# The in-projection in another order, with all low parts of its weights on VectorE

## What was changed

The a_gate tile 2 is multiplied before the a_val tile 1 (ORDER), so that tiles 0 and 2 come first. GLU and the prompt's 31-tap convolution run one channel group after the other, the first as soon as tiles 0 and 2 are there. All 24 low parts are on DVE, at new places in its order: those of tiles 11 and 12 before the recurrence's first wait and right behind its scans. The adaLN groups of layer 0 move to other positions, and the first ones use a second buffer (ADA_BUF). The b and a columns are turned one tile earlier, and POOL makes the first diagonal earlier.

```diff
@@ -96,7 +96,8 @@
 
 
 AG = 4
-ADA_POS = ((0, 1, 3, 5, 6, 8, 10, 11, 13, 15, 16, 18), (0, 2, 5, 7, 10, 12, 15, 17))
+ADA_POS = ((0, 1, 2, 3, 4, 6, 8, 10, 12, 14, 16, 18), (0, 2, 5, 7, 10, 12, 15, 17))
+ADA_BUF = (0, 1, 0, 1) + (0, 1, 0, 1) + (0,) * 16
 ADA_FIRST = L * M_ADA // AG - sum(len(p) for p in ADA_POS)
 ADA0 = (ADA_FIRST, ADA_FIRST + len(ADA_POS[0]))
 ADA_BATCH = (0,) + ADA0 + (L * M_ADA // AG,)
@@ -115,8 +116,9 @@
         FILL[_s, _l], TILE[_s, _l] = _f, _t
         _f += _nf
         _t += _nt
-DVE_LOW = (0, 1, 2, 6, 7, 8, 9, 10, 11, 12, 13, 14, 15, 20, 21, 22, 23)
-POOL_LOW = (3, 4, 5, 16, 17, 18, 19)
+ORDER = (0, 2, 1, 3) + tuple(range(4, M_CONV))
+DVE_LOW = tuple(range(M_IN))
+POOL_LOW = ()
 LATE = -(-20 * CW // P) * P
 FFN_HIGH, FFN_LOW = M_IN, len(DVE_LOW)
 IN_HIGH, IN_LOW = (0, M_IN + 2 * G3), (0, len(DVE_LOW) + 2 * G3)
@@ -360,10 +362,8 @@
 
         def wait_ada(eng, g):
 
-            if g < ADA_FIRST:
-                eng.wait_ge(ada_in[g % 2], 16 * AG * (g // 2 + 1))
-            else:
-                eng.wait_ge(ada_in[0], 16 * AG * (g + 1 - ADA_FIRST // 2))
+            b = ADA_BUF[g]
+            eng.wait_ge(ada_in[b], 16 * AG * ADA_BUF[0:g + 1].count(b))
 
 
         @block.sync
@@ -391,22 +391,25 @@
                         ada_load(g * AG, g % 2, g - 1 if g > 1 else None)
                         if g % 2 == 1:
                             for i in (g - 1, g):
-                                w_load(io["w_in"][0, i], 0, i, None)
+                                w_load(io["w_in"][0, ORDER[i]], 0, i, None)
                 else:
                     for i in range(RING):
-                        w_load(io["w_in"][l, i], f0, i, f0 + i - RING + 1)
+                        w_load(io["w_in"][l, ORDER[i]], f0, i, f0 + i - RING + 1)
                     for k in range(KD):
                         sp.wait_ge(S["x_ready"], X_DONE[2 * l] - 2 * (KD - 1 - k))
                         sp.dma_start(x_d[:, k, :], xT[:, k, :]).then_inc(S["x_parked"] if k < KD - 2 else S["x_parked_last"], 16)
                     sp.wait_ge(S["out_states"], 16 * 7 * l)
 
                 ada_load(AG * ADA0[l], 0, ADA0[l] - (1 if l == 0 else 0))
-                g = ADA0[l] + 1
+                if l == 0:
+                    ada_load(AG * (ADA0[l] + 1), 1, ADA0[l])
                 for p in range(M_CONV):
                     w_load(io["w_in"][l, p + RING], f0, p + RING, f0 + p + 1)
-                    if p in ADA_POS[l][:-1]:
-                        ada_load(AG * g, 0, g)
-                        g += 1
+                    if p in ADA_POS[l]:
+                        g = ADA0[l] + ADA_POS[l].index(p)
+                        after = [i for i in range(g + 1, ADA_BATCH[2 + l]) if ADA_BUF[i] == ADA_BUF[g]]
+                        if after:
+                            ada_load(AG * after[0], ADA_BUF[g], g + 1)
                 for s in range(RING):
                     w_load(io["w_out"][l, s], FILL["out", l], s, FILL["out", l] + s - RING + 1)
                 sp.wait_ge(S["w_used"], FILL["z", l] + M_Z)
@@ -515,7 +518,7 @@
         def beside(pe, l, p):
 
             mm = pe.matmul
-            if p == 1:
+            if p == 0:
                 pe.wait_ge(S["ab_rows"], l + 2)
                 mm(PB[6][:, 0:4 * 8].rearrange("p (q c) -> p q c", q=AG), RS[:, 0:P], quads[:, :, 0:8], start=True, stop=True)
                 mm(PB[6][0:TS, 32:40], RS[0:Q, P:P + TS], ident[0:Q, 0:8], start=True, stop=True).then_inc(S["ab_k"], 1)
@@ -1170,7 +1173,7 @@
                         pending = None
                     if p in ADA_POS[l]:
                         wait_ada(pe, g)
-                        ada_mms(pe, 0, ROW[0])
+                        ada_mms(pe, ADA_BUF[g], ROW[0])
                         pending = g
                         g += 1
                     beside(pe, l, p)
@@ -1239,11 +1242,7 @@
         def beside_act(act, l, p):
 
             fn = act.activation
-            if p == 0:
-                act.wait_ge(S["ab_k"], (2 * KD + 1) * l + 2 * KD)
-                fn(RS[:, 0:P], PB[5][:, 0:P], ACT.Copy)
-                fn(RS[0:Q, P:P + TS], PB[5][0:Q, P:P + TS], ACT.Copy).then_inc(S["ab_rows"], 1)
-            if p == 2:
+            if p == 1:
                 act.wait_ge(S["ab_gates"], l + 1)
                 fn(SM[:, 1, :], SM[:, 0, :], ACT.Exp).then_inc(S["small_exp"], 1)
                 fn(SM[:, 11, :].rearrange("p (n h) -> p n h", h=H), ABt[:, :, 0:H], ACT.Tanh, scale=0.5).then_inc(S["small_exp"], 1)
@@ -1783,13 +1782,16 @@
                     normed_rows(2 * l)
 
                 f0 = FILL["in", l]
+                act.wait_ge(S["ab_k"], (2 * KD + 1) * l + 2 * KD)
+                fn(RS[:, 0:P], PB[5][:, 0:P], ACT.Copy)
+                fn(RS[0:Q, P:P + TS], PB[5][0:Q, P:P + TS], ACT.Copy).then_inc(S["ab_rows"], 1)
                 act.wait_ge(S["pads_ready"], 3 * l + 1)
                 g = ADA0[l]
                 for p in range(M_CONV):
                     act.wait_ge(S["w_used"], f0 + p + 1)
                     if p == QKV + 8:
                         act.wait_ge(S["lru_new"], l + 1)
-                    tile_out(p, PM[p % 2], PS[p % 2], p % 2, l)
+                    tile_out(ORDER[p], PM[p % 2], PS[p % 2], p % 2, l)
                     in_high(l, p + 3)
                     if p in ADA_POS[l]:
                         row_out(g % 2, g + 1, ROW[0])
@@ -1867,12 +1869,20 @@
                         rest[c] = sample_tap(XL[:, c, :], pj[:, LRU_X + c, SO:CW], WQ, w, k, rest[c], S["conv_l"], bias)
                         main[c] = prompt_tap(XL[:, c, :], pj[:, LRU_X + c, :], WQ, w, k, main[c], S["conv_l"], bias)
 
-            def conv_a(first, last, main):
+            def conv_a(c, first, last, mark):
+                o = PC["conv_a_w"][0] + c * WA
                 for k in range(first, last):
-                    for c in range(2):
-                        o = PC["conv_a_w"][0] + c * WA
-                        main[c] = prompt_tap(XA[:, c, :], UA[:, c, :], WA, PA[:, l, o:o + WA], k, main[c], S["conv_a"], par("conv_a_b", l, c))
-                return main
+                    mark = prompt_tap(XA[:, c, :], UA[:, c, :], WA, PA[:, l, o:o + WA], k, mark, S["conv_a"], par("conv_a_b", l, c))
+                return mark
+
+            def glu(c):
+                for b in range(2):
+                    dve.wait_ge(free_s[b], t0 // 2 + c + 1)
+                sv = lambda ap: ap.rearrange("p (b c) -> p b c", c=WQ - 1 + NS)[:, :, WQ - 1:]
+                dve.scalar_tensor_tensor(UA[:, c, WA - 1:AO], pj[:, A_GATE + c, WQ - 1:SO], 1.0, pj[:, A_VAL + c, WQ - 1:SO], ALU.add, ALU.mult).then_inc(S["glu_ready"], 1)
+                us = UA[:, c, AO:CA].rearrange("p (b c) -> p b c", c=WA - 1 + NS)[:, :, WA - 1:]
+                dve.scalar_tensor_tensor(us, sv(pj[:, A_GATE + c, SO:CW]), 1.0, sv(pj[:, A_VAL + c, SO:CW]), ALU.add, ALU.mult).then_inc(S["glu_ready"], 1)
+                dve.wait_ge(S["glu_ready"], 4 * l + 2 * (c + 1))
 
             def conv_q(i):
                 dve.wait_ge(free_s[i % 2], (t0 + QKV + i) // 2 + 1)
@@ -1882,6 +1892,7 @@
                     rest = sample_tap(QC[:, i, :], pj[:, QKV + i, SO:CW], WQ - 1, PA[:, l, o:o + WQ], k - 1, rest, S["conv_q"])
                     main = prompt_tap(QC[:, i, :], pj[:, QKV + i, :], WQ - 1, PA[:, l, o:o + WQ], k - 1, main, S["conv_q"])
 
+            in_low(dve, l, 3)
             dve.wait_ge(S["ab_k"], (2 * KD + 1) * (l + 1))
             then(dve.tensor_copy(ABt[:, 0:4, :], PB[6][:, 0:32].rearrange("p (n c) -> p n c", c=8)))
             then(dve.tensor_copy(ABt[0:TS, 4, :], PB[6][0:TS, 32:40]))
@@ -1891,6 +1902,9 @@
             then(dve.tensor_tensor(v3(10), ABt[:, :, H:2 * H], b3(par("dt_bias", l, 0, H)), ALU.add))
             dve.scalar_tensor_tensor(sm(0), sm(10), -1.0, sm(10), ALU.mult, ALU.min).then_inc(S["ab_gates"], 1)
             then(dve.tensor_scalar(sm(10), sm(10), 0.0, None, ALU.max))
+            glu(0)
+            in_low(dve, l, 4)
+            mark = conv_a(0, 0, 8, None)
             dve.wait_ge(S["small_exp"], 9 * l + 3)
             log1p_steps(sm(3), sm(1), sm(13), sm(14), sm(10))
             then(dve.tensor_tensor(v3(3), v3(3), b3(SM[:, 12, 0:H]), ALU.mult))
@@ -1899,15 +1913,10 @@
             dve.tensor_tensor(GSEL[:], SM[0:TS, 3, 16:20].unsqueeze(1).broadcast_to([TS, NB, H]),
                               bm.unsqueeze(2).broadcast_to([TS, NB, H]), ALU.mult).then_inc(S["small_ready"], 1)
 
-            for c in range(2):
-                dve.wait_ge(free_s[c], t0 // 2 + 2)
-                sv = lambda ap: ap.rearrange("p (b c) -> p b c", c=WQ - 1 + NS)[:, :, WQ - 1:]
-                dve.scalar_tensor_tensor(UA[:, c, WA - 1:AO], pj[:, A_GATE + c, WQ - 1:SO], 1.0, pj[:, A_VAL + c, WQ - 1:SO], ALU.add, ALU.mult).then_inc(S["glu_ready"], 1)
-                us = UA[:, c, AO:CA].rearrange("p (b c) -> p b c", c=WA - 1 + NS)[:, :, WA - 1:]
```

(42 more changed lines are left out.)

## What the kernel has to compute

```python
mod = (c_act @ p['w_ada'][l] + p['b_ada'][l])[:, None, :]          # 1024 x 6144
sh1, sc1, g1, sh2, sc2, g2 = jnp.split(mod, 6, axis=-1)
h = rmsnorm(x, p['norm1'][l]) * (1 + sc1) + sh1
proj = h @ p['w_in'][l]
a_val, a_gate, qkv, z, b_raw, a_raw, lru_x, lru_g = jnp.split(proj, ...)
u = a_val * jax.nn.sigmoid(a_gate)
u, new_conv_a = causal_dwconv(u, s_conv_a, p['conv_a_w'][l])         # 31 taps, 256 channels
qkv_c, new_qkv = causal_dwconv(qkv, s_qkv, p['conv_qkv_w'][l])       # 4 taps, 1536 channels
g = -jnp.exp(p['gdn_a_log'][l]) * jax.nn.softplus(a_raw + p['gdn_dt_bias'][l])
xc, new_conv_lru = causal_dwconv(lru_x, s_conv_lru, p['conv_lru_w'][l])
hs, new_lru = rg_lru(xc + p['conv_lru_b'][l], s_lru, ...)            # gates, scan over time
y_c = rmsnorm(hs * jax.nn.gelu(lru_g), p['lru_norm'][l])
```

## The kernel as it stood

| | |
|---|---|
| time, median of 3 runs | 2027.04 us (2026.76 to 2037.53) |
| the profiled execution: time, span | 2029.57 us, 2027.8 us |
| PE matmul busy | 1810.6 us (89%) |
| DVE busy | 980.6 us (48%) |
| ACT busy | 793.1 us (39%) |
| POOL busy | 370.9 us (18%) |
| chain that ended last | PE 79%, DVE 10%, ACT 4%, DMA 3%, issue 2%, POOL 1% |

### Profiler output for the unedited kernel

The page is one execution under the profiler, slowest core; times in us unless marked ns, Lnnn a source line. Parts: engine busy times, 40 slices in busy tenths (PEclk is TensorE's granted clock), DMA queues, the critical chain, the costliest instruction groups (busy, mean ns, idle before and its releaser), DMA issues.

```text
span 2027.8 us, 39123 instructions
## 1 busy us (share of the span) xinstructions
PE 1810.6 (89%) x15536; PEld 1642.6 (81%) x15536; DVE 980.6 (48%) x1875; ACT 793.1 (39%) x1645; POOL 370.9 (18%) x488
## 2 busy tenths in 40 slices
PE   4898987899999999998888889964999999999983
PEld 3788876878999999997887778743899898899772
DVE  4298543625333233334886344143726717628335
ACT  3435653514222122233446444033526517527332
POOL 2188320211000000013883221101000000000001
PEclk9899997799999999999989986976999999999996
DMA  8354531043555455525342301107679679779663
GB/s 316 125 188 168 182 98 59 2 151 118 167 170 159 127 165 170 173 83 184 136 151 95 128 9 48 42 2 275 190 243 335 208 251 317 224 267 313 205 228 126
DMA packets 89174, 334.61 MB, mean 165 GB/s; under 512 B 10722, under 2 KB 11330, under 8 KB 87458
## 3 DMA queue, kind: packets, MB, share of 16 engines
q1 hardware_dynamic: 80930, 301.21, 45.1%
q0 software_dynamic: 5120, 20.43, 2.8%
q10 hardware_dynamic: 2944, 10.49, 1.5%
HBM read 280.26 MB, written 51.81 MB: 164 GB/s over the span
## 4 chain that ended last, share of the span: by engine, by line
PE 79%; DVE 10%; ACT 4%; DMA 3%; issue 2%; POOL 1%; SPq 1%; DVEq 0%; ACTq 0%; POOLq 0%
PE PB L862 14%; PE PB L864 13%; PE PB L863 13%; PE PB L1056 8%; PE PB L1053 7%; PE PB L1054 3%; PE PB L1104 2%; PE PB L1103 2%; PE PB L489 1%; PE PB L737 1%; PE PB L1194 1%; DVE XA L1840 1%; PE PB L753 1%; PE PB L1117 1%; DVE QC L1840 1%
## 5 line engine op out<-in xcount | busy, mean ns | idle before, releaser
L864 PE MATMUL PB<-IH,WLO 128*128 128x288 f32 x768 | 232.3, 302 | 0.0
L1053 PE MATMUL PB<-XX,UH 128*128 128x512 f32 (+3 forms) x704 | 213.2, 370 | 1.5 <-DVEq L2274 1.5
L862 PE MATMUL PB<-HH,VH 128*128 128x288 f32 x704 | 210.5, 299 | 2.0 <-DVE HL L2431 2.0
L863 PE MATMUL PB<-HL,VH 128*128 128x288 f32 x704 | 209.0, 297 | 0.0
L864 PE MATMUL PB<-HH,VL 128*128 128x288 f32 x704 | 208.3, 296 | 0.0
L1054 PE MATMUL PB<-XX,UL 128*128 128x256 f32 (+3 forms) x704 | 181.5, 258 | 0.0
L864 PEld LDWEIGHTS PB<-IH,WLO 128*128 128x128 f32 x768 | 150.9, 196 | 0.0
L1053 PEld LDWEIGHTS PB<-XX,UH 128*128 128x128 f32 x704 | 132.8, 189 | 12.4 <-DVEq L2274 1.9
L2259 DVE TENSOR_TENSOR UL<-ring,UH 128x1024 fp32r<-128x1024 f32 x88 | 107.0, 1224 | 67.6 <-ACT UH L1561 66.2
L862 PEld LDWEIGHTS PB<-HH,VH 128*128 128x128 f32 x704 | 133.1, 189 | 2.5 <-issue 2.2
L1054 PEld LDWEIGHTS PB<-XX,UL 128*128 128x128 f32 x704 | 134.6, 191 | 0.1
(11 more groups left out here) (523 smaller groups left out, 4460.6 us busy)
## 6 DMA issues: line engine op xcount, KB each, us to landing
SS<-in_w_ada SPq DMA_DIRECT2D x88, 512.0 KB, 6.1
ring<-in_moe_gu SPq DMA_DIRECT2D x88, 512.0 KB, 4.7
RX<-in_moe_gu SPq DMA_DIRECT2D x88, 512.0 KB, 4.6
ring<-in_w_in SPq DMA_DIRECT2D x48, 512.0 KB, 3.7
RX<-in_moe_dn SPq DMA_DIRECT2D x44, 512.0 KB, 4.5
ring<-in_moe_dn SPq DMA_DIRECT2D x44, 512.0 KB, 4.6
ring<-in_ffn_gu SPq DMA_DIRECT2D x41, 512.0 KB, 4.3
moe_in<-CO SPq DMA_DIRECT2D x30, 512.0 KB, 5.4
```

The source lines that it names most:

```text
L862: pe.matmul(out, a[0], b[0], start=first, stop=False)
L863: pe.matmul(out, a[0], b[1], start=False, stop=False)
L864: return pe.matmul(out, a[1], b[0], start=False, stop=last)
L1053: mm(PB[b][:, 0:2 * c], UH[:, s, cols], wide_x(p)[:, k, :], start=(k == 0), stop=False)
```

## Timing with the edit

The edit saved 2.5% of the run time.

The changed kernel took 1979.88 us (median of 4 runs, 1977.15 to 1981.17) beside 2029.4 us of the kernel before (median of 4, 2026.76 to 2037.53): 49.5 us less, ratio 0.9748 with a 95% interval of 0.9716 to 0.9779. The forecast was 2008 us with a range of 1997 to 2022 us. The direction was right and the gain was over twice the forecast.

The account below looks back on a forecast made before the run. PE was taken as nearly full, losing only a few waits. Gains of 8 + 11 + 2 = 21 us, less about 2 for new small waits, gave 2027 - 19 = 2008 us, 8 times in 10 between 1997 and 2022 us.

Parts of the forecast that it names:

- GpSimd's first diagonal: In the chain of each layer, POOL's first diagonal of 1.06 us goes off it: 1 us a layer, 2 us in all.
- The move of seven low parts a layer off GpSimd: DVE takes seven low parts a layer at 1.22 us, 8.5 us; starting some 14 us sooner, it should fit them in.
- The low parts of tiles 11 and 12: Around the recurrence in DVE's order, in both layers: moving them gains 11 of 15.4 us of PE's waits.
- The adaLN weights: In layer 0 PE waits 10.3 us for them, 7.8 at one group; a second buffer gains 8 us.
- The later groups following each other more densely: In layer 0's adaLN loads: the reason why only 8 of the 10.3 us wait were counted as gained.
- The new order of the tiles: With tiles 0 and 2 first, DVE's taps, begun at 960 us, can start some 14 us sooner, making room for extra work.
- The other side: DVE, full in this stretch, has no room: 14 low parts add 17 us, no gains, 2044 us; chance of slower 0.08.

## Review

### Why the forecast was right in direction and too small

The forecast was 19 us off 2027 us; 49.5 us came off. TensorE ran nearly full there, and its waits were the thing to count; that much held. Three steps of the sum failed. GpSimd's first diagonal (a matrix that the delta rule's first product takes) was priced at its own 1.06 us in place of TensorE's wait for it, 6.9 us. The move of seven low parts a layer off GpSimd was put at nothing, and without it the kernel took 14.6 us more. And no term held the slower clock behind a long wait. The main cause of the measured gain is that TensorE lost three kinds of long waits and the slow stretches behind them: for low parts 15.4 us before and none after, for GpSimd's first diagonal 13.7 and 4.0 us, for adaLN weights 18.6 and 9.8 us. That is 33.9 us of waiting. In the in-projection and its end nearly the same matmuls also took 12.0 us less busy time, since long waits were followed by work at a lower clock (in one place 0.50 of full speed for 6.1 us behind a wait of 7.0 us). The earlier convolution on GpSimd and the low parts taken off it are what let these gains last to the end of the stretch: without both, the other three moves gave 22.2 us.

- **The low parts of tiles 11 and 12: right, counted too small.** 11 us were counted of 15.4, because the rest was expected to come back at the layer norm and the q convolutions. It did not come back. With these two low parts put back behind the recurrence the kernel took 1997.9 us, 18.0 us more: 12.5 us of waiting and, in the two stretches where it lies, 3.7 us more busy time at a lower clock (0.94 and 0.91 in place of 1.00 and 0.96). The term left out the clock.
- **The adaLN weights: right, counted too small.** 8 us were counted of a 10.3 us wait. With the old places and the single buffer the kernel took 1992.0 us, 12.1 us more, and layer 0's stretch from the first tiles to the gates was 65.9 us again at a clock of 0.92, where the changed kernel has 1.00. The later groups following each other more densely cost nothing: the wait left between 50 and 245 us is 0.6 us. What the places and the buffer do apart was not run.
- **GpSimd's first diagonal: the wrong number was read.** "1.06 us in the chain, 1 us a layer" is the time of the instruction. TensorE's wait for it was 6.8 and 6.9 us, because the diagonal stood in GpSimd's order behind the last state copy and four transfer issues. With it put back there the kernel took 1992.0 us, 12.1 us more, not 2. The wait is in the trace of the kernel before and ends at 269.8 and 1118.0 us; the waits that the forecast counted were read from stretches that end at 262 and 1110 us.
- **The seven low parts taken from GpSimd: counted as harmless, they are a gain.** The forecast asked whether VectorE had room for 8.5 us more work a layer. With the seven back on GpSimd the kernel took 1994.5 us, 14.6 us more. On GpSimd they were not free: a 64-element tap of VectorE took 2.41 us in place of 0.27 while a low part ran beside it, and the three early ones delay GpSimd's own convolution, for which TensorE then waits 5.2 us in layer 1. With the late four alone on GpSimd it was 1983.0 us, so the three early ones on top account for 11.5 us; they were not run by themselves. That VectorE's busy time grew by only 9.6 us for 14 more low parts of 1.2 us fits the held taps going away.
- **The new order of the tiles: seen for VectorE, missed for GpSimd.** The forecast used the earlier GLU as room for VectorE, and the room was there: in layer 1 its first tap began 6.6 us behind the start of the first tiles' stretch, in place of 21.9 us. The GLU also starts GpSimd's samples' part of the 31-tap convolution, a chain of about 99 us in the kernel before (960.2 to 1059.1 us in layer 1) whose result TensorE takes at 1060.6 us, with 1.5 us to spare. In the changed kernel it runs from 917.3 to 1023.0 us, longer but begun sooner, and so moves with TensorE, whose sum over it begins at 1022.8 us: in layer 1 nothing is left to spare. Without the new order and the move of the low parts, the three other moves (the adaLN places and buffer, the places of low parts 11 and 12, the early diagonal) gave 2007.5 us, 22.2 us off the 2029.7 us beside them, and TensorE waited 6.3 us for that convolution in layer 1. The forecast priced just these three moves and came to 2008 us; that this is so near is chance. Its terms were 8, 11 and 2 us; in that run the waits for adaLN weights, low parts and the diagonal fell by 9.7, 8.6 and 9.7 us, PE was busy 7.3 us less, and longer waits for the convolution and the squares took 12.3 us back.
- **The other side did not happen.** VectorE was thought to have perhaps no room, with 17 us of extra low parts on the path. No wait of TensorE for a low part is listed in the changed kernel.

In order, the steps give 2029.7 us to 2007.5 us (three moves), to 1994.5 us (new order), to 1979.9 us (all low parts on VectorE): 22.2 + 13.0 + 14.6 = 49.8 us. By the ratios to the kernel before they are 21.5, 9.1 and 20.5 us, so these parts are known to some 6 us. Undone one at a time from the changed kernel, the adaLN places, low parts 11 and 12, the diagonal and the move off GpSimd cost 12.1 + 18.0 + 12.1 + 14.6 = 56.8 us, more than 49.5, so they do not simply add. What the tile order, the GLU by group and the earlier b and a columns each do of the 13.0 us was not run apart.

### What to carry to other kernels

Price a move by the wait that the bound engine has for the result, and follow the lists of waits past the last instruction of the stretch; the length of the moved instruction says little. Before counting a removed wait as gain, look for the next producer that finishes just in time (here GpSimd's convolution, 1.5 us ahead of its use), and ask whether the change moves that one too. Add to a long wait of TensorE the slow stretch behind it, and before calling an elementwise operation on GpSimd free, look whether VectorE's instructions beside it grow, as the taps here did from 0.27 to 2.41 us.

### What the hardware showed

A GpSimd subtraction of two 128x1024 float32 tiles (2.3 to 3.0 us) held a tap of VectorE that began beside it to its end: with the seven low parts back on GpSimd one tap of 64 elements ran from 1039.98 to 1042.39 us, 2.41 us in place of 0.27, beside a subtraction from 1039.34 to 1042.31 us. VectorE's 64-element taps of the q convolutions, layer 1 of the kernel before (count, busy us, mean ns, idle before):

```profile
L1854 DVE SCALAR_TENSOR_TENSOR QC<-PJ,PA,QC 128x64 f32<-128x64 f32 x36 | 14.7, 409 | 11.0 <-ACT QC L1698 11.0
```

and of the kernel after, where GpSimd makes no low part (the window ends two taps earlier):

```profile
L1856 DVE SCALAR_TENSOR_TENSOR QC<-PJ,PA,QC 128x64 f32<-128x64 f32 x34 | 9.8, 287 | 8.4 <-ACT QC L1697 8.4
```

This agrees with the Trainium skill, "SBUF — State Buffer", section "Who interferes with whom": a VectorE instruction with two inputs in SBUF contends with a GpSimd instruction that reads SBUF, the ports that they share are an exclusive lock, and the order of issue decides which of the two is blocked. The taps have two such inputs.

In the kernel before (layer 1, the wait for tile 11's low part) the granted clock after a wait of 7.0 us was 0.50 for 6.1 us of dense matmuls, and 1.00 in the next 10.0 us. After a wait of 3.1 us in the changed kernel (at the second layer-norm sum of layer 0) the next 39.0 us kept 1.00.
